# Layer norm from turned blocks, with its factors in the modulation, and reordered feed-forward tiles

### What is the reference?

```python
def layer_norm(x, g, b):
    mu = jnp.mean(xf, axis=-1, keepdims=True)
    var = jnp.mean(jnp.square(xf - mu), axis=-1, keepdims=True)
    return (xf - mu) * lax.rsqrt(var + LN_EPS) * g + b

def modulate(h, shift, scale):
    return h * (1.0 + scale) + shift

def post_norm(h, delta, g, b):
    return layer_norm(DEEPNORM_ALPHA * h + delta, g, b)

def half_ffn(h, shift, scale, gate, w_in, w_out, g, b):   # twice a layer
    xm = modulate(h, shift, scale)
    a, u = jnp.split(xm @ w_in, 2, axis=-1)
    y = (jax.nn.silu(a) * u) @ w_out
    return post_norm(h, 0.5 * gate * y, g, b)
```

### Which lines change?

The norm's statistics are taken per token: PE transposes ("turns") blocks of `h` into PSUM between the steps of the last row tile, DVE takes `bn_stats` of each pair of blocks and merges them with `bn_aggr`. Mean and reciprocal deviation, one column for each 128 tokens, are spread back over all partitions by small matmuls with the identity, into two banks, and DVE centres and divides from there. Gain and shift of the norm are folded ahead of time into scale and shift of the modulation that follows; ACT writes `h` with gain, shift and ALPHA applied behind each modulated block. The first two column tiles of a feed-forward run as a pair, block by block (`c_pair`). The first row tile of each part takes the output blocks in another order, and waits by bank for the hidden blocks that still occupy it. In the last feed-forward (`ffn11`) the norm is applied whole, as before, with the new statistics.

```diff
+        def c_pair(pe, n, outs, cols, ready):
+
+            tile_ready(pe, n + 1)
+            for k in range(KD):
+                ready(k)
+                for t in range(2):
+                    slot = (n + t) % RING
+                    for b in range(2):
+                        at = slice(k * 256 + b * P, k * 256 + b * P + P)
+                        last = mm3(pe, outs[t][b], whi[:, slot, at], wlo[:, slot, at],
+                                   xm[:, 0, k, cols], xm[:, 1, k, cols], k == 0)
+                    if k == KD - 1:
+                        last.then_inc(tile_used, 1)
...
-        def d_unit(pe, n, slot, outs, xs, first, signal=None, shared=False):
+        def d_unit(pe, n, slot, outs, xs, first, signal=None, shared=False, order=range(KD), bank_free=None, between=None):
 
 
             tile_ready(pe, n, shared)
@@ -315,7 +334,9 @@
 
             if signal is None:
                 for kk in range(2):
-                    for ko in range(KD):
+                    for ko in order:
+                        if bank_free is not None and kk == 0:
+                            bank_free(ko)
                         last = one(kk, ko)
             else:
                 for ko in range(KD):
@@ -323,6 +344,11 @@
                         last = one(kk, ko)
                     if ko < KD - 1:
                         last.then_inc(signal.sem, 1)
+                    else:
+                        last.then_inc(tile_used, 1)
+                    if between is not None:
+                        between(pe, ko)
+                return
...
+                for part in parts:
+                    at = layer * 3 + part // 3 - 1
+                    if part % 3 == 0 and at >= 0:
+                        shift, scale = mods[:, s, layer, part], mods[:, s, layer, part + 1]
+                        run(nc.vector.tensor_tensor(fold[:, :], scale, v("ln_b", at * KD, KD), ALU.mult))
+                        run(nc.vector.tensor_tensor(shift, shift, fold[:, :], ALU.add))
+                        run(nc.vector.tensor_tensor(scale, scale, v("ln_g", at * KD, KD), ALU.mult))
...
             def act(self, act):
-                if self.norm:
-                    self.norm.gain(act, 0)
                 for k in range(KD):
                     if self.norm:
-                        if k + 1 < KD:
-                            self.norm.gain(act, k + 1)
-                        act.wait_ge(affine.sem, self.g + k + 1)
+                        act.wait_ge(normed.sem, self.norm.n + k + 1)
                     if k >= 2:
                         act.wait_ge(xm_r.sem, self.r + k - 1)
                     for s in range(self.s):
...
+                    if self.norm and k >= 1:
+                        self.keep(act, k - 1)
+                if self.norm:
+                    self.keep(act, KD - 1)
+
+            def keep(self, act, k):
+                w, i = slice(0, self.width), self.norm.index * KD + k
+                act.wait_ge(xm_f.sem, self.f + self.s * (k + 1))
+                nc.scalar.activation(h[:, k, w], h[:, k, w], ACT.Identity, bias=aff[:, 1, i:i + 1],
+                                     scale=aff[:, 0, i:i + 1]).then_inc(affine.sem, 1)
+
+            def kept(self, dve):
+                if self.norm:
+                    dve.wait_ge(affine.sem, self.g + KD)
+                else:
+                    dve.wait_ge(xm_a.sem, self.a + KD)
 
             def dve(self, dve):
                 w = slice(0, self.width)
                 if self.norm:
-                    for k in range(3):
-                        self.norm.divide(k)
+                    self.norm.divide(dve, 0)
+                    self.norm.divide(dve, 1)
+                    self.norm.centre(2)
                 for k in range(KD):
-                    if self.norm and k + 3 < KD:
-                        self.norm.divide(k + 3)
                     dve.wait_ge(xm_f.sem, self.f + self.s * (k + 1))
                     nc.vector.tensor_copy(xm[:, 0, k, w], tmp[:, k % 2, w]).then_inc(xm_h.sem, 1)
                     dve.wait_ge(xm_h.sem, self.h + k + 1)
                     nc.vector.tensor_tensor(xm[:, 1, k, w], tmp[:, k % 2, w], xm[:, 0, k, w].bitcast(F32),
                                             ALU.subtract).then_inc(xm_r.sem, 1)
-                    nc.vector.tensor_scalar(h[:, k, w], h[:, k, w], ALPHA, None, ALU.mult).then_inc(xm_a.sem, 1)
+                    if not self.norm:
+                        nc.vector.tensor_scalar(h[:, k, w], h[:, k, w], ALPHA, None, ALU.mult).then_inc(xm_a.sem, 1)
+                        continue
+                    if k + 2 < KD:
+                        self.norm.divide(dve, k + 2)
+                    if k + 3 < KD:
+                        self.norm.centre(k + 3)
...
+            def dve(self, dve, norm=None):
                 outs = d_outs(self.width)
                 for ko in range(KD):
+                    if norm is not None and ko >= 4 and ko % 2 == 0:
+                        norm.chunks(dve, ko // 2 - 2)
...
+                if norm is not None:
+                    norm.chunks(dve, 2)
+                    norm.chunks(dve, 3)
...
+            def blocks(self, i):
+
+                if self.width == TOK:
+                    return pair(i).rearrange("p k (t f) -> p k t f", f=P)
+                return ps(i).rearrange("p (k t f) -> p k t f", k=2, f=P)
+
+            def turn(self, pe, k):
+
+                pe.wait_ge(res.sem, self.after.r + self.after.s * (k + 1))
+                for t in range(self.t):
+                    last = pe.transpose(self.blocks(k // 2)[:, k % 2, t, :], h[:, k, t * P:t * P + P], ident)
+                if k % 2:
+                    last.then_inc(st_turned.sem, 1)
+
+            def between(self, pe, ko):
+
+                if self.width == TOK:
+                    if ko >= 2:
+                        self.turn(pe, ko - 2)
+                elif ko % 2 and ko >= 3:
+                    self.turn(pe, ko - 3)
+                    self.turn(pe, ko - 2)
 
             def pe(self, pe):
-                w = slice(0, self.width)
-                for k in range(KD):
-                    pe.wait_ge(res.sem, self.after.r + self.after.s * (k + 1))
-                    last = pe.matmul(ps(0)[:, w], ones_one[:, 0:P], h[:, k, w], start=(k == 0), stop=(k == KD - 1))
-                last.then_inc(mean_done.sem, 1)
-                for k in range(KD):
-                    pe.wait_ge(squared.sem, self.q + k + 1)
-                    pe.matmul(ps(1)[:, w], ones_one[:, 0:P], tmp[:, k % 2, w], start=(k == 0),
-                              stop=(k == KD - 1)).then_inc(var_step.sem, 1)
+                self.turn(pe, KD - 2)
+                self.turn(pe, KD - 1)
+                for i, (sem, n, src) in enumerate(((totalled.sem, self.tot + self.t, total[:, :, 0]),
+                                                   (inverted.sem, self.r + 1, scale4[:, 1, :]))):
+                    pe.wait_ge(sem, n)
+                    for t in range(self.t):
+                        last = pe.matmul(ps(6 + i)[:, t * P:t * P + P], src[:, t:t + 1].to_broadcast([P, P]), ident,
+                                         start=True, stop=True)
+                    last.then_inc(widened.sem, 1)
+
+            def chunks(self, dve, i):
+
+                dve.wait_ge(st_turned.sem, self.tn + i + 1)
+                for t in range(self.t):
+                    nc.vector.bn_stats(chunk[:, t, i, :], self.blocks(i)[:, :, t, :]).then_inc(chunked.sem, 1)
 
             def dve(self, dve):
-                w = slice(0, self.width)
-                dve.wait_ge(mean_done.sem, self.m + 1)
-                for k in range(KD):
-                    nc.vector.scalar_tensor_tensor(out=h[:, k, w], in0=ps(0)[:, w], scalar=-1.0 / D, in1=h[:, k, w],
-                                                   op0=ALU.mult, op1=ALU.add).then_inc(cent.sem, 1)
-                dve.wait_ge(std_done.sem, self.s + 1)
-                nc.vector.reciprocal(tmp[:, 3, w], tmp[:, 2, w]).then_inc(rstd_done.sem, 1)
-                dve.wait_ge(rstd_done.sem, self.r + 1)
+                for t in range(self.t):
+                    dve.wait_ge(chunked.sem, self.ch + 3 * self.t + t + 1)
+                    nc.vector.bn_aggr(total[:, t, :], chunk[:, t, :, :].rearrange("p a b -> p (a b)"))\
+                        .then_inc(totalled.sem, 1)
+                dve.wait_ge(rooted.sem, self.q + 1)
+                nc.vector.reciprocal(scale4[:, 1, 0:self.t], scale4[:, 0, 0:self.t]).then_inc(inverted.sem, 1)
+                dve.wait_ge(widened.sem, self.p + 1)
+                self.centre(0)
+                self.centre(1)
+                dve.wait_ge(widened.sem, self.p + 2)
                 if self.whole:
                     for k in range(KD):
-                        self.divide(k)
-
-            def divide(self, k):
+                        if k + 2 < KD:
+                            self.centre(k + 2)
+                        self.divide(dve, k)
+
```

(117 more changed lines are left out.)

### Where does the old version spend its time?

The page is one execution under the profiler, slowest core; times in us unless marked ns, Lnnn a source line. Parts: engine busy times, 40 slices in busy tenths (PEclk is TensorE's granted clock), DMA queues, the critical chain, the costliest instruction groups (busy, mean ns, idle before and its releaser), DMA issues.

```text
span 3299.2 us, 43487 instructions
## 1 busy us (share of the span) xinstructions
PE 2885.9 (87%) x16419; PEld 2446.5 (74%) x16419; DVE 1676.9 (51%) x2217; ACT 1222.7 (37%) x1362; POOL 1366.3 (41%) x1033
## 2 busy tenths in 40 slices
PE   9799998877899998999989679986878599999986
PEld 3587875656687876878768469976768499999975
DVE  1431316754431315313163742346786689888883
ACT  0221215443321214212143533335343177777752
POOL 0454544886354543544436548845747000000021
PEclk9899999988999999999999879988989799999997
DMA  8322222443122221222213324522423199999970
GB/s 311 139 91 90 91 88 105 157 178 132 64 101 90 90 89 64 102 82 97 89 63 132 116 96 167 181 94 104 152 90 131 61 342 352 362 355 360 358 281 16
DMA packets 70866, 500.03 MB, mean 152 GB/s; under 512 B 7908, under 2 KB 9988, under 8 KB 10436
## 3 DMA queue, kind: packets, MB, share of 16 engines
q1 hardware_dynamic: 67680, 492.86, 41.0%
q10 hardware_dynamic: 3048, 5.18, 0.5%
HBM read 496.71 MB, written 1.29 MB: 151 GB/s over the span
## 4 chain that ended last, share of the span: by engine, by line
issue 34%; POOL 33%; PE 23%; DVE 5%; ACT 1%; POOLq 0%; DMA 0%; DVEq 0%; ACTq 0%
POOL wlo L224 33%; PE bank L274 7%; PE bank L276 7%; PE bank L275 7%; DVE tmp L1661 1%; PE bank L575 0%; PE bank L2115 0%; DVE tmp L1680 0%; ACT tmp L1623 0%; ACT whi L267 0%; DVE wlo L232 0%; DVE small L1663 0%; DVE tmp L1657 0%; DVE hid L2254 0%; DVE work L587 0%
## 5 line engine op out<-in xcount | busy, mean ns | idle before, releaser
L224 POOL TENSOR_TENSOR wlo<-raw,whi 128x512 fp32r<-128x512 f32 x1028 | 1365.8, 1361 | 1900.4 <-ACT whi L251 1794.7
L251 ACT CAST whi<-raw 128x2048 fp32r<-128x2048 f32 x254 | 483.8, 1906 | 1417.0 <-PE bank L276 1417.0
L274 PE MATMUL bank<-xm,whi 128*128 128x512 f32 (+1 forms) x2432 | 847.8, 349 | 124.0 <-DVE xm L459 46.1
L275 PE MATMUL bank<-xm,whi 128*128 128x512 f32 (+1 forms) x2432 | 838.5, 345 | 0.0
L276 PE MATMUL bank<-xm,wlo 128*128 128x512 f32 (+1 forms) x2432 | 837.9, 345 | 0.0
L274 PEld LDWEIGHTS bank<-xm,whi 128*128 128x128 f32 x2432 | 477.6, 196 | 191.9 <-issue 81.7
L276 PEld LDWEIGHTS bank<-xm,wlo 128*128 128x128 f32 x2432 | 477.5, 196 | 50.4
L275 PEld LDWEIGHTS bank<-xm,whi 128*128 128x128 f32 x2432 | 478.5, 197 | 48.9 <-issue 0.2
L232 DVE TENSOR_TENSOR wlo<-raw,whi 128x2048 fp32r<-128x2048 f32 x141 | 323.2, 2292 | 40.3 <-ACT whi L267 40.1
L750 DVE TENSOR_TENSOR work<-work,bank 128x512 f32<-128x512 f32 (+1 forms) x88 | 54.6, 621 | 540.3 <-ACT work L735 540.3
L274 PE MATMUL bank<-hid,whi 128*128 128x512 f32 (+1 forms) x704 | 263.6, 375 | 45.4 <-DVE hid L757 45.4
(11 more groups left out here) (352 smaller groups left out, 3920.1 us busy)
## 6 DMA issues: line engine op xcount, KB each, us to landing
raw<-stream SPq DMA_DIRECT2D x422, 1024.0 KB, 4.8
tmp<-stream SPq DMA_DIRECT2D x48, 1024.0 KB, 4.8
h<-x_t ACTq DMA_DIRECT2D x1, 2048.0 KB, 9.7
out<-work ACTq DMA_DIRECT2D x1, 1024.0 KB, 4.8
late_rows<-tmp ACTq DMA_DIRECT2D x36, 4.0 KB
work<-constants ACTq DMA_DIRECT2D x1, 320.0 KB, 3.0
tmp<-constants ACTq DMA_DIRECT2D x1, 256.0 KB, 3.6
work<-constants ACTq DMA_DIRECT2D x1, 256.0 KB, 2.8
```

The costliest lines, as they stand in the source:

```text
L224: last = nc.gpsimd.tensor_tensor(wlo[:, slot, part], raw[:, slot, part], whi[:, slot, part].bitcast(F32), ALU.subtract)
L251: nc.scalar.copy(whi[:, slot, :], raw[:, slot, :]).then_inc(hi_done, 1)
L274: pe.matmul(out, w_hi, x_hi, start=start, stop=False, skip_group_check=True)
L275: pe.matmul(out, w_hi, x_lo, start=False, stop=False, skip_group_check=True)
```

### How fast was the old version?

| | |
|---|---|
| median of 3 runs | 3296.21 us (3295.71 to 3299.64) |
| profiled execution, its time | 3301.03 us |
| profiled execution, span | 3299.2 us |
| PE busy | 2885.9 us, 87% |
| DVE busy | 1676.9 us, 51% |
| ACT busy | 1222.7 us, 37% |
| POOL busy | 1366.3 us, 41% |
| mean granted PE clock | 0.934 |

### Faster or slower?

The edit saved 3.4% of the run time.

The changed kernel takes 3184.34 us (median of 4 runs, 3183.34 to 3191.44) against 3297.52 us for the kernel before on the same chip: ratio 0.9664, 95% interval 0.9653 to 0.9676.

A forecast was written before the change was run, and what follows sets the result against it. One chain through PE, DVE and ACT was taken to set the time where the change acts. Savings of 40 + 11 + 30 + 8 - 2 = 87 us gave 3209 us, range 3188 to 3236 us.

The forecast's parts named there:

- Norms over 512 tokens: At each of four such norms, PE's gap of 25 us falls to about 11 us; net saving 10 us each, 40 together.
- Turns give 4 us back per norm: Within the last row tile before a 512-token norm, 28 turns cost 4 us, as eight took 1.10 us.
- Norms over 256 tokens: The two norms with half the columns save about 11 us together.
- Pairs save 8 us: Paired first column tiles at four entries fill gaps left by DVE's 2.0 us a block, saving about 8 us.
- Centring and dividing in DVE's loop: Both stay in DVE's loop at the attention and mLSTM entries and cost 1 us each, 2 us in the sum.
- Reordered row tiles save 30 us: Before down projections PE waits 45.4 us in eight stops; six blocks, 18 matmuls and 4 us fill them, saving 30 us.
- What is saved in front stays saved: The long expert phase behind the change is fed by DMA and untouched, so savings ahead of it remain.
- The way to the slower side: Turns wait for DVE, entries run at its pace, first pairs wait for a split tile: 3305 us; slower 0.03.

### Why was the prediction too cautious: the forecast of 87 us against 113 us measured?

The kernel got 113 us faster, and the main cause is that PE stops for less time: at the first norm over 512 tokens for 10.7 us where it was 25.0 us, and ahead of the row tiles for 14.9 us in all where it was 45.4 us. That cause was forecast; the price of the waits ahead of the row tiles was not.

With the changes put back one after the other, the medians are 3235.8 us without the reordered row tiles, 3244.0 us without the paired column tiles too, and 3299.8 us for the kernel before in the same series (3297.5 us beside the changed kernel): 51, 8 and 56 us. Part of these differences lies in code that the kernels share. Stage by stage in the profiled executions (by the start of each cast of a weight tile on ACT), from the first modulated block to the last norm, the reorder is worth 45 us, the pairs 14 us and the norm 44 us; 2.6 us more lie in front of these stages and 11 us behind them.

- **Norms over 512 tokens: the gap of 25 us shrinks to 11 us.** Right: 10.7 us measured at the first. With the old statistics put back alone, all else kept, the gap was 23.6 us and the kernel took 3232.6 us, 48 us more (some 6 us of it behind the last norm, as said below). So the two rounds of sums and the wide reciprocal were the gap.
- **Turns give 4 us back per norm.** Too much: the last row tile grew by 2.35 us. The forecast put 28 turns within it, at 1.10 us for eight; the trace has 20 there, 0.12 us each, and 12 behind the tile's last matmul, where they are part of the 10.7 us. So it was the count more than the price. Over four norms this saved 6.6 us more than forecast.
- **Norms over 256 tokens save 11 us together.** Nearly right: 9.8 us stage by stage in the kernel with the new norm alone; 13.9 us in the changed kernel, where a pair's share is in it.
- **Pairs save 8 us.** The medians without the reorder differ by 8.1 us with and without pairs, but that agreement is luck: the four entries themselves differ by 11.6 us, and 1.9 us at the start and 5.5 us behind the last norm, in code that is the same, go the other way.
- **Centring and dividing in DVE's loop cost the attention and mLSTM entries 1 us each.** The pace there is 2.25 us a block, where it was 2.0. The stages with these entries saved 12.2 and 11.8 us, turns aside, against a gap that shrank by 14 us at the first, so the cost is nearer 2 us each.
- **Reordered row tiles save 30 us. This is the step that failed, a term that was mis-sized.** The waits fell from 45.4 to 14.9 us, by 30.5 us, just as forecast. But the eight tiles saved 42.9 us, and 44.4 us in the comparison with the reorder put back alone. What was left out: PE, after 5 to 7 us of idle time, restarted at 1.2 GHz and ran its first matmuls 0.43 us apart, not 0.23. In the kernel before, 17.8 us lay in such slow starts at these eight places (94.5 us for eight tiles that take 76.7 us at the pace of the tiles behind them). The term was the waits alone; the sum put the slow matmuls behind them at nothing. Shown directly: seven idle matmuls that only keep PE busy in each of these waits made the kernel before 17.3 us faster, though the hidden block came no earlier, and 13.4 us of that lay in the eight tiles. The Trainium skill, "TensorE: Matmul & The Clock Gate", section "What's actually happening", says that throttled is the default state and activity releases it, with 1.2 and 2.4 GHz as the two levels; the trace agrees: behind the wait of 5.3 us in the first feed-forward the granted clock was 0.50 (1.2 GHz) in the first 4 us and 1.00 (2.4 GHz) from 8 us on.
- **What is saved in front stays saved.** It did, and 11 us came on top between the last norm and the end, in code that is the same. Two places can be named. In the differential attention a DVE operation with two inputs in SBUF takes 0.48 us, or 1.48 to 1.58 us where POOL's subtraction starts at about the same time: six times before and four times after. At one of the two places that differ, PE's granted clock was lower too (0.62 against 1.00 over the next 4 us). From the last norm to behind this attention the six kernels with six such meetings took 251.2 to 251.4 us, and the two with four and three took 246.9 us. The Trainium skill, "SBUF — State Buffer", section "Who interferes with whom", says that a DVE instruction with two SBUF inputs contends with a GpSimd instruction that reads SBUF. The trace agrees, with one addition: two of these operations that had begun 0.10 and 0.17 us ahead of POOL's subtraction overlapped it and still took 0.48 us. The other place is the end of the experts, where DVE idled 3.14 us before its next instruction, with nothing to wait for in the records, and 0.61 us after; in all runs built from the changed kernel the long idle time was absent, and in the kernel before and its variant with idle matmuls it was there. What causes it stays open. The changed kernel and the one with the new norm alone were the quickest behind the last norm: with the plain order of the row tiles, the old statistics or the unfolded factors put back in the changed kernel, the profiled executions took 5.8 to 6.1 us more there, in code that none of these edits touches.
- **The way to the slower side: turns waiting for DVE, entries at DVE's pace, the first pair waiting for a split tile.** The first did not come; the entries' pace cost what is said above, and the stage of the first feed-forward's pair, which starts beside POOL's first subtractions, gained only 0.8 us. With the new norm alone, without the pair, this stage lost 1.6 us, so the pair brought 2.4 us there.

The operation that meets POOL's subtraction or not, in the differential attention, in the kernel before (durations min, median, max, and who waited for it):

```profile
L1680 DVE SCALAR_TENSOR_TENSOR tmp<-tmp,small x16: 483/485/1489, 2368.6 to 2451.0; 128x256 f32<-128x256 f32 x16
...
  PE bank L1596: 23.2, 7
```

And in the changed kernel:

```profile
L1790 DVE SCALAR_TENSOR_TENSOR tmp<-tmp,small x16: 483/484/1577, 2261.3 to 2343.1; 128x256 f32<-128x256 f32 x16
...
  PE bank L1706: 20.1, 7
```

The two profiled executions differ by 117 us, so the forecast missed 30 us there: 13 us are the clock at the row tiles, 11 us lie behind the last norm, 3 us at the start of the program, before the first modulated block, and 3 us are what norms, turns, pairs and entries together brought above their 57 us. Folding was not sized by itself in the forecast. Undone, it costs 18.5 us when DVE divides three blocks ahead (3202.8 us, about 11 us of it in the stages that it touches), and 47 us when DVE still divides only two ahead (3231.6 us). Together with the statistics' 48 us this is more than the norm's 56 us: the two are worth more together than one by one, as folding beside the old statistics shortened the gap at a norm by only 1.4 us.

### What carries over to other kernels?

A wait of the matmul engine can cost more than its own length, through the slow matmuls behind it: where the granted clock in the windows falls after the wait, add the excess of the next matmuls over their full pace, read from the same trace. Statistics along the partition axis came cheaper here by turning blocks inside the last accumulation tile, where DVE had room, than by sums with ones behind it (a gap of 10.7 us against 23.6 us). When two engines hand blocks to each other in program order, count how many blocks ahead each one works before judging an edit by its time: with one block less of lead an 18 us change showed as 47 us. And check the stages that an edit does not touch: here they moved by up to 6 us between kernels built from the changed one, as much as a small term of the forecast.

### What did the hardware show that was not expected?

- Work that computes nothing shortened the kernel: seven matmuls of 384 columns, 4.7 us together, in each of eight waits made the kernel before 17.3 us faster.
- With these idle matmuls in the waits, three gaps between PE's matmuls of 2.48, 2.57 and 2.57 us (start to start) were left. One of 2.57 us kept the full clock, and the other two were followed by seven matmuls each at 0.43 us; three gaps of 1.31 us lost nothing. In the changed kernel gaps of 2.87 and 2.95 us were followed by seven such matmuls each, and another of 2.95 us by none. Which way a gap of that size goes, no run here tells.
- 20 turns of 128x128 in float32 lengthened a tile of matmuls by 2.35 us, 0.12 us each; `bn_stats` over 256 elements from PSUM took 0.34 us each (2.73 us for eight), and the merge of four chunks 0.15 us (0.61 us for four).
